# MoE passes of 128 token rows, with the expert weights split in two parts on the chip

**Trace summary.** One profiled execution on the slowest core, in us unless ns is written; L12 is line 12 of the kernel. 1 busy time (PEld: TensorE's weight loads), 2 busy tenths in 40 slices (PEclk: granted clock), 3 DMA queues, 4 the chain that ended last, 5 costly groups with the idle time before them and its releaser, 6 DMA issues.

```text
span 2690.8 us, 63156 instructions
## 1 busy us (share of the span) xinstructions
PE 2470.8 (92%) x28806; PEld 1550.5 (58%) x28806; DVE 800.0 (30%) x1438; ACT 650.0 (24%) x983; POOL 575.9 (21%) x353
## 2 busy tenths in 40 slices
PE   5998899779999999796987899999999999999997
PEld 3676777547878777575776644444444444344444
DVE  2147665542222224438665310000000010101002
ACT  1243554332222222354554200000000000000002
POOL 4332543323433344244443100000000000000000
PEclk8999899889999999898998899999999999999999
DMA  7542001314344443220002699989898989899990
GB/s 252 195 150 66 3 4 35 125 48 172 125 174 139 157 141 103 79 85 5 4 35 65 238 357 345 366 337 368 325 384 324 386 325 380 329 360 346 374 356 37
DMA packets 197707, 544.88 MB, mean 202 GB/s; under 512 B 6704, under 2 KB 80704, under 8 KB 191808
## 3 DMA queue, kind: packets, MB, share of 16 engines
q1 hardware_dynamic: 193728, 528.50, 53.4%
q10 hardware_dynamic: 3712, 12.24, 1.3%
HBM read 535.47 MB, written 5.24 MB: 201 GB/s over the span
## 4 chain that ended last, share of the span: by engine, by line
PE 82%; DVE 8%; ACT 4%; issue 3%; DMA 1%; POOL 1%; ACTq 0%; POOLq 0%; DVEq 0%; SPq 0%
PE bank L721 25%; PE bank L724 12%; PE bank L318 9%; PE bank L319 8%; PE bank L320 8%; PE bank L1756 2%; PE bank L1752 2%; PE bank L1767 1%; PE bank L694 1%; PE bank L1633 1%; PE bank L752 1%; PE bank L709 1%; PE bank L712 1%; DVE arena L1294 1%; PE bank L1729 1%
## 5 line engine op out<-in xcount | busy, mean ns | idle before, releaser
L721 PE MATMUL bank<-arena 128*32 128x512 f32 (+1 forms) x6624 | 813.8, 559 | 19.8 <-issue 18.4
L724 PE MATMUL bank<-arena 128*32 128x256 f32 (+1 forms) x6624 | 488.6, 362 | 0.0
L308 POOL TENSOR_TENSOR w_lo<-arena,w_hi 128x2048 fp32r<-128x2048 f32 x78 | 354.2, 4543 | 621.5 <-ACT w_hi L302 621.5
L724 PEld LDWEIGHTS bank<-arena 128*32 128x32 f32 x6624 | 219.1, 110 | 433.8 <-issue 408.4
L318 PE MATMUL bank<-h_hi,w_hi 128*128 128x512 f32 (+1 forms) x1008 | 391.6, 388 | 46.6 <-DVE h_lo L1239 40.9
L319 PE MATMUL bank<-h_lo,w_hi 128*128 128x512 f32 (+1 forms) x1008 | 376.5, 374 | 0.0
L320 PE MATMUL bank<-h_hi,w_lo 128*128 128x512 f32 (+1 forms) x1008 | 376.4, 373 | 0.0
L721 PEld LDWEIGHTS bank<-arena 128*32 128x32 f32 x6624 | 210.1, 110 | 147.2 <-issue 39.4
L318 PEld LDWEIGHTS bank<-h_hi,w_hi 128*128 128x128 f32 x1008 | 194.3, 193 | 112.6 <-issue 61.0
L636 DVE TENSOR_TENSOR arena<-arena,bank 128x768 f32<-128x768 f32 (+2 forms) x45 | 31.3, 713 | 699.2 <-ACT arena L511 699.2
L319 PEld LDWEIGHTS bank<-h_lo,w_hi 128*128 128x128 f32 x1008 | 195.1, 194 | 34.9 <-issue 5.1
(11 more groups left out here) (269 smaller groups left out, 2596.5 us busy)
## 6 DMA issues: line engine op xcount, KB each, us to landing
arena<-in_moe_w_dram SPq DMA_DIRECT2D x189, 2048.0 KB, 9.5
arena<-in_w_mod_dram SPq DMA_DIRECT2D x48, 1024.0 KB, 5.0
arena<-in_ffn_w_dram SPq DMA_DIRECT2D x42, 1024.0 KB, 7.1
arena<-in_w_in_dram SPq DMA_DIRECT2D x26, 1024.0 KB, 6.5
arena<-in_w_out_dram SPq DMA_DIRECT2D x8, 1024.0 KB, 9.5
x_store<-arena ACTq DMA_DIRECT2D x2, 2048.0 KB, 6.5
arena<-x_store ACTq DMA_DIRECT2D x2, 2048.0 KB, 8.7
arena<-in_ctx_dram ACTq DMA_DIRECT2D x1, 1024.0 KB, 10.9
```

The lines of the kernel that those rows point to most:

```text
L308: pool.tensor_tensor(lo, slot_view(splits[i][0]), hi, ALU.subtract).then_inc(sem("w_lo"), 1)
L721: mm(bank[b][64 * h + 32 * c:64 * h + 32 * c + 32, 0:n // 2], xa[:, 32 * c:32 * c + 32], w[:, n // 2 * h:n // 2 * (h + 1)], start=first, s ...
L724: ins = mm(bank[b + 1][blk(q), 0:n // 4], xb, w[:, n // 4 * q:n // 4 * (q + 1)], start=first, stop=last)
```

**Timings so far.**

| what | before |
|---|---|
| time, median of 3 runs | 2700.69 us (2696.38 to 2700.87) |
| the profiled execution: time, span | 2692.56 us, 2690.8 us |
| mean granted TensorE clock | 0.965 |
| 1530 to 2690 us (MoE and end): TensorE busy, clock, DMA | 1126.33 of 1160 us, 0.99, 334 GB/s |
| 1760 to 1880 us: TensorE busy, clock, DMA share | 117.71 of 120 us, 0.99, 0.92 (349 GB/s) |
| the same: VectorE, ScalarE, GpSimd busy | 9.96, 8.03, 0.00 us |
| chain that ended last: TensorE's share | 82%, of it 25% and 12% in the two MoE matmul lines (L721, L724) |

**Computes.**

```python
D_MODEL = 1024; SEQ = 256; D_FF = 7 * D_MODEL // 2; N_EXPERTS = 8; TOP_K = 2

def swiglu(x, w1, w3, w2):
    return (jax.nn.silu(x @ w1) * (x @ w3)) @ w2

def moe_ffn(x, w_router, b_router, w1, w3, w2):
    logits = (x @ w_router + b_router).astype(jnp.float32)
    top_v, top_i = lax.top_k(logits, TOP_K)
    top_w = jax.nn.softmax(top_v, axis=-1)
    gate = jnp.sum(jax.nn.one_hot(top_i, N_EXPERTS, dtype=jnp.float32) * top_w[..., None], axis=-2).astype(x.dtype)
    out = gate[..., 0:1] * swiglu(x, w1[0], w3[0], w2[0])
    for e in range(1, N_EXPERTS):
        out = out + gate[..., e:e + 1] * swiglu(x, w1[e], w3[e], w2[e])
    return out
```

**Change tried.** A pass holds 128 rows in place of 96. A unit of weights is 128x1024 elements (512 KB) in place of 128x4096, the ring has 14 of them, and each pass has 84 units. ScalarE copies each unit to its upper part (7 buffers), which may be overwritten when TensorE has finished the unit seven before; the lower part is made in place, in the ring slot, on VectorE for two units of three and on GpSimd for the third. Tokens and hidden rows are split likewise. TensorE makes three float32r products of 128 rows by 512 columns where it made plain float32 products on column tiles. ScalarE and VectorE run up to 5 units (LEAD) ahead across the points where they need TensorE's result.

```diff
-    MRING = 7
-    MUNIT = 4096
-    SLOTS = 96
+    MRING = 14
+    MUNIT = 1024
+    SLOTS = 128
+    NHI, LEAD = 7, 5
...
+        def moe_hi(act, i, j):
+
+            n = used[j % MRING] + j // MRING + 1
+            act.wait_ge(sem(f"slot{j % MRING}"), 16 * (TURNS * i + n))
+            if not isinstance(i, int) or i or j >= NHI:
+                act.wait_ge(sem("m_unit"), NU * i + j - NHI + 1)
+            act.activation(MHI[j % NHI], area(o_ring + (j % MRING) * MUNIT, MUNIT), ACT.Copy).then_inc(sem("m_hi"), 1)
+
+        def on_pool(j):
+            return j % 3 == 2
+
+        def moe_lo(eng, unit_eng, i, j, done):
+
+            unit_eng.wait_ge(sem("m_hi"), NU * i + j + 1)
+            eng.tensor_tensor(MLO[j % MRING], area(o_ring + (j % MRING) * MUNIT, MUNIT), MHI[j % NHI], ALU.subtract) \
+               .then_inc(sem(done), 1)
...
             def item(i, more):
+                done = NHI
                 for s in range(NC):
-                    act.wait_ge(sem("m_unit"), NU * i + place[units_of("w1", s)[-1]] + 1)
+                    for j in range(done, ends("w1", s) + LEAD):
+                        moe_hi(act, i, j)
+                    act.wait_ge(sem("m_unit"), NU * i + ends("w1", s))
                     act.wait_ge(sem("m_g"), NC * i + s + 1)
-                    for src, cols in spans(0, s):
-                        ins = act.activation(SGM[:, cols], src, ACT.Sigmoid)
-                    ins.then_inc(sem("m_sig"), 1)
+                    act.activation(SGM[:, 0:CHUNKS[s][1]], chunk(0, s), ACT.Sigmoid).then_inc(sem("m_sig"), 1)
...
-            def tiled(b, n, xa, xb, w, first, last):
-
-
-                for h in range(2):
-                    for c in range(2):
-                        mm(bank[b][64 * h + 32 * c:64 * h + 32 * c + 32, 0:n // 2], xa[:, 32 * c:32 * c + 32],
-                           w[:, n // 2 * h:n // 2 * (h + 1)], start=first, stop=last)
-                for q in range(4):
-                    ins = mm(bank[b + 1][blk(q), 0:n // 4], xb, w[:, n // 4 * q:n // 4 * (q + 1)], start=first, stop=last)
+            def rows(b, n, xh, xl, wh, wl, first, last):
+
+                for h in range(n // 512):
+                    c = slice(512 * h, 512 * h + 512)
+                    mm(bank[b + h][:], xh, wh[:, c], start=first, stop=False)
+                    mm(bank[b + h][:], xl, wh[:, c], start=False, stop=False)
+                    ins = mm(bank[b + h][:], xh, wl[:, c], start=False, stop=last)
                 return ins
...
+            moe_pool(pool)
```

More of the change, by code:

```diff
@@ L400, in hybrid_kernel @@
         io = table(P)
-        io_slot = table(2 * P)
         it_n = table(4, NE)[0:1]
@@ L405, in hybrid_kernel @@
         it_i = table(3 * NI)[0:1].bitcast(i32)
-        XTK = area(o_mix, 2, D)
-        FA = area(o_mix + 2048, KD, TL)
+        XTKH = cut("xtk_hi", o_mix, 2, D)
+        XTKL = cut("xtk_lo", o_mix + 2048, 2, D)
         OUTT = area(o_mix, 2, D)
[L409 to L418, removed]
+        o_w = o_ring + MRING * MUNIT
+        FA = area(o_w, KD, TL)
+        GSM, SGM, YS = area(o_w + 2048, 1024), area(o_w + 3072, 1024), area(o_w + 4096, 1024)
+        GTH, GTL = cut("gt_hi", o_w + 5120, 8, P), cut("gt_lo", o_w + 6144, 8, P)
+        XGH, XGL = cut("xg_hi", o_w + 7168, KD, SLOTS), cut("xg_lo", o_w + 8192, KD, SLOTS)
+        SEL = cut("sel", o_w + 9216, 2, SLOTS)
+        SG = area(o_w + 9472, 2, SLOTS)
+        SGT = area(o_w + 9728, TL)
+        o_hi = o_w + 9984
+        MHI = [cut(f"m_hi{b}", o_hb + b * MUNIT if b < 4 else o_hi + (b - 4) * MUNIT, MUNIT) for b in range(NHI)]
+        MLO = [cut(f"m_lo{r}", o_ring + r * MUNIT, MUNIT) for r in range(MRING)]
+        assert o_hi + (NHI - 4) * MUNIT <= o_m + 5888 and table_at[0] <= o_ln, (table_at, o_ln)
         def unit_rows(u):
@@ L435, in hybrid_kernel @@
         NU = len(order)
-        assert NU % MRING == 0
+        assert NU % MRING == 0 and NU % NHI == 0
         TURNS = NU // MRING
@@ L439, in hybrid_kernel, with ends, chunk @@
         used = [len(range(r, len(units), RING)) if r < RING else 0 for r in range(MRING)]
[L441 to L446, removed]
+        def ends(kind, s):
+            return place[units_of(kind, s)[-1]] + 1
+        def chunk(b, s):
+            return ps[:, b:b + 2, :].rearrange("p b n -> p (b n)")[:, 0:CHUNKS[s][1]]
@@ L448, in turned @@
         def turned(b, s):
-            n = CHUNKS[s][1] // 512 * 3
+            n = CHUNKS[s][1] // P
             return ps[:, b:b + 2, :].rearrange("p b (f n) -> p (b f) n", n=P)[:, 0:n], n
+        def moe_hi(act, i, j):
[4 more added lines that the diff above has]
+            act.activation(MHI[j % NHI], area(o_ring + (j % MRING) * MUNIT, MUNIT), ACT.Copy).then_inc(sem("m_hi"), 1)
@@ new lines, in on_pool, with lo_vector @@
+        def on_pool(j):
[4 more added lines that the diff above has]
+               .then_inc(sem(done), 1)
+        def lo_vector(dve, i, first, end):
+            for j in range(first, end):
+                if not on_pool(j):
+                    moe_lo(nc.vector, dve, i, j, "m_lo")
@@ new lines, in lo_pool, with wait_lo, moe_pool @@
+        def lo_pool(pool, i, first, end):
+            for j in range(first, end):
+                if on_pool(j):
+                    moe_lo(nc.gpsimd, pool, i, j, "m_lo_p")
+        def wait_lo(pe, i, j):
+            if on_pool(j):
+                pe.wait_ge(sem("m_lo_p"), NU // 3 * i + j // 3 + 1)
+            else:
+                pe.wait_ge(sem("m_lo"), NU // 3 * 2 * i + j - j // 3 + 1)
+        def moe_pool(pool):
+            lo_pool(pool, 0, 0, LEAD)
+            pool.wait_ge(sem("items"), 1)
+            last = pool.value_load(it_i[0:1, 2 * NI:2 * NI + 1], min_val=NE - 1, max_val=NI - 1)
+            with pool.Fori(0, last) as i:
+                lo_pool(pool, i, LEAD, NU)
+                lo_pool(pool, i + 1, 0, LEAD)
+            lo_pool(pool, last, LEAD, NU)
@@ L453, in moe_slot, with moe_parts @@
         def moe_slot(j):
             return area(o_ring + (j % MRING) * MUNIT, MUNIT).rearrange("p (k n) -> p k n", k=unit_rows(order[j]))
+        def moe_parts(j):
+            return [w[:].rearrange("p (k n) -> p k n", k=unit_rows(order[j])) for w in (MHI[j % NHI], MLO[j % MRING])]
         def moe_sp(sp):
@@ L491, in moe_act @@
                     act.wait_ge(sem("xtkT"), 2 * t + h + 1)
-                    act.activation(XTK[:, t, 512 * h:512 * h + 512], bank[1 + h][:], ACT.Copy).then_inc(sem("xtk"), 1)
+                    act.activation(XTKH[:, t, 512 * h:512 * h + 512], bank[1 + 2 * t + h][:], ACT.Copy) \
+                       .then_inc(sem("xtk_hi"), 1)
             act.wait_ge(sem("gate_d"), 1)
@@ L496, in gather @@
             def gather(i):
-                for r in range(2):
+                for r, dst in enumerate((XGH, XGL)):
                     act.wait_ge(sem("m_ga"), 2 * i + r + 1)
-                    act.activation(XG[:, 4 * r:4 * r + 4, :], pk(r, 4, SLOTS), ACT.Copy).then_inc(sem("m_xg"), 1)
+                    act.activation(dst, ps[:, 2 * r:2 * r + 2, :].rearrange("p b (k n) -> p (b k) n", n=SLOTS), ACT.Copy) \
+                       .then_inc(sem("m_xg"), 1)
             def gate_rows(i, s):
@@ L503, in gate_rows @@
                 src, n = turned(4, s)
-                act.activation(GT[:, 0:n], src, ACT.Copy).then_inc(sem("m_gt"), 1)
+                act.activation(GTH[:, 0:n], src, ACT.Copy).then_inc(sem("m_gt_hi"), 1)
             def item(i, more):
+                done = NHI
                 for s in range(NC):
-                    act.wait_ge(sem("m_unit"), NU * i + place[units_of("w1", s)[-1]] + 1)
+                    for j in range(done, ends("w1", s) + LEAD):
+                        moe_hi(act, i, j)
+                    act.wait_ge(sem("m_unit"), NU * i + ends("w1", s))
                     act.wait_ge(sem("m_g"), NC * i + s + 1)
-                    for src, cols in spans(0, s):
-                        ins = act.activation(SGM[:, cols], src, ACT.Sigmoid)
-                    ins.then_inc(sem("m_sig"), 1)
+                    act.activation(SGM[:, 0:CHUNKS[s][1]], chunk(0, s), ACT.Sigmoid).then_inc(sem("m_sig"), 1)
                     if s:
                         gate_rows(i, s - 1)
+                    done = ends("w3", s) + LEAD
+                    for j in range(ends("w1", s) + LEAD, done):
+                        moe_hi(act, i, j)
                     if s == 2:
                         act.wait_ge(sem("m_sgT"), i + 1 + 1)
-                        act.activation(SGT, bank[4][:], ACT.Copy).then_inc(sem("m_sgt"), 1)
+                        act.activation(SGT, bank[4][:, 0:TL], ACT.Copy).then_inc(sem("m_sgt"), 1)
+                for j in range(done, NU):
+                    moe_hi(act, i, j)
                 gate_rows(i, NC - 1)
                 if more:
+                    for j in range(3):
+                        moe_hi(act, i + 1, j)
                     gather(i + 1)
+                    for j in range(3, NHI):
```

(114 more changed lines are left out.)

**Predicted.** TensorE was taken to set the MoE stage's pace, DMA close behind. Nine passes of 124 us (1,116) become eight of about 130 (1,040): 2700.7 - 76 = 2625, rounded down to 2622 us, 8 times in 10 between 2592 and 2660.

**Outcome.** Run time went up by 3.5%.

The changed kernel took 2796.34 us (median of 4 runs, 2786.16 to 2799.72) against 2698.53 us before (median of 4), a ratio of 1.0348 with a 95% interval of 1.033 to 1.0365: 98 us slower, where 76 us less were forecast. The profiled execution took 2799.72 us with a span of 2798.0 us and a mean clock of 0.963.

What follows compares the result with a forecast made beforehand.

Steps and rivals of the forecast that it cites:

- Eight passes: MoE stage: with 128 rows per pass no expert has over 128 tokens, so eight passes replace nine, removing 124 us.
- the other side: MoE stage: busiest expert has over 128 tokens, nine passes of 130 us remain, about 2750 us; chance of slower 0.16.
- The splits run beside TensorE: MoE pass: ScalarE some 100 us, VectorE 90, GpSimd 28 x 2.3 us, all beside TensorE within a pass of 130 us.
- the forecast for nine passes: MoE stage: if the busiest expert has over 128 tokens, nine passes of 130 us remain, about 2750 us.
- Products, +6 us per pass: TensorE in a MoE pass: six float32r matmuls per unit take 1.36 us, not 1.29; products grow from 108 to 114 us.
- the rest of a pass: MoE pass outside the products: gather, transposes and scatter stay near their 11 us.
- DMA: MoE weight loads: the same 44 MB per pass at 380 GB/s take 116 us, and DMA does not end last.
- The 2 us of stalls per pass: MoE pass: splitting engines run in order and stop at each chunk for TensorE, adding 2 us, partly paid by existing idle time.

**Why the prediction was wrong.**

The main cause of the measured outcome: the subtractions on VectorE and on GpSimd, each reading two inputs from SBUF, exclude one another. VectorE's took 2.10 us on average in place of 1.22, VectorE became the limit, and a pass took 135.1 us (average over seven passes in the middle). With the same 84 subtractions all on VectorE a pass took 124.75 us and the kernel 2701.83 us, no different from before. Nine passes at 10.35 us more are 93 us, and the changed kernel's 2796.34 us lie 94.5 us above that run. The gain that was forecast had gone with another step: nine passes ran, and not eight.

Point by point:

- **Eight passes.** The forecast removed one pass, worth 124 us, on the guess that no expert has over 128 tokens. This failed: 756 loads of 84 per pass are nine passes. With one pass taken out the changed kernel took 2658.08 us, faster than before; with nine passes and no conflict it took 2701.83 us, as before. So this step took the whole gain, and the conflict turned what was left into a loss. The forecast said itself that the trace before does not show the counts of tokens, and gave the other side a chance of only 0.16. Its range holds the 2658.08 us, but by luck: a pass was longer there than forecast.
- **The splits run beside TensorE.** The forecast added each engine's work alone: VectorE 90 us per pass, GpSimd 28 x 2.3 us, both under 130. This failed, and is why even the forecast for nine passes, 2750 us, was too low. In a pass of 134.55 us VectorE was busy for 130.57 us; a subtraction took 2.10 us on it in place of 1.3, and 2.95 us on GpSimd in place of 2.3. The price of 1.3 us came from an operation with one input in a PSUM bank, and such operations kept it (1.21 us with GpSimd at work beside). GpSimd's price came from the dense layer, where VectorE's costliest work beside it reads from PSUM; two streams with two SBUF inputs each were not in the rows that the prices were taken from.
- The Trainium skill states such a conflict on its page "SBUF — State Buffer", section "Who interferes with whom": a VectorE instruction with two SBUF inputs contends with a GpSimd instruction that reads SBUF, and one with at most one SBUF input (outside the 2-port performance modes) does not. The traces here agree: 1.21 us with one input in PSUM, up to 3.45 us with both in SBUF, and with GpSimd out of it 1.23 us at most over 756 subtractions. The Trainium skill's summary on the same page, "Summary: rules for kernel authors", has the second one to issue blocked until the first finishes. That fits the 3.4 us that either engine's subtraction took when GpSimd had every second unit. It does not fit GpSimd at every sixth unit: there, in eight of nine passes, one subtraction on GpSimd waited through eight in a row on VectorE and took 11.3 us, and the measurement decides.
- **Products, +6 us per pass.** The pace of the float32r matmuls was right (0.227 us), and so were 108 us of products becoming 114. The net was not: the forecast held the rest of a pass at 11 us on both sides. By subtraction the rest was 125.7 - 108.4 = 17.3 us before and 124.75 - 114.3 = 10.5 us with all subtractions on VectorE, so without the conflict a pass became 1 us shorter, not 6 us longer. That the forecast for nine passes, 2750 us, came within 46 us of the measured time is luck: its 130 us per pass were 5 us above the 124.75 us without the conflict, and that hid half of the 10.35 us that the conflict cost.
- **DMA.** Right that it does not end last: with all subtractions on VectorE, at a pass of 124.75 us, its share was 0.94 with TensorE never idle. The 2 us of stalls per pass that the forecast named did not show there either.

**What to carry to other kernels.**

Before work is moved from VectorE to GpSimd, see where both read from: where both take two inputs from SBUF, as here, their times nearly add up as on one engine, and GpSimd needs twice as long per element (2.40 against 1.22 us for 128x1024). Each step in that direction made it worse: with 0, 14, 28 and 42 of the 84 units on GpSimd the kernel took 2701.83, 2758.02, 2796.34 and 2886.56 us (14 and 42: one run each). Read such a group by its shortest, median and longest duration, not by its mean: two kinds of the same shape under one line are a sign that something else holds the engine up. And where a gain hangs on a number in the data (here how many rows the fullest group has), forecast both cases at their full price before one is chosen.

**What the runs showed of the hardware.**

- With GpSimd at every second unit the two engines mostly alternated, some 3.41 us a pair. With GpSimd at every sixth, an unbroken run of VectorE subtractions kept one GpSimd subtraction from ending for 11.4 us, where it takes 2.4 us undisturbed: the turn does not always pass after each instruction. What decides when it passes was not found.
- A short VectorE operation with a single tensor from SBUF was held up too: the scaling of a 128x128 selection matrix by one factor per row (line 686) took 0.29 us at most with GpSimd out of it, and up to 2.50 us in the changed kernel.
- With a third of the matmuls left out, TensorE's granted clock in the passes fell from 1.00 to between 0.87 and 0.91, with TensorE busy for 91 to 95 of 120 us, and the kernel was no faster than with all of them.
